# Second MLP: down product with activations stationary and weights moving, summed in PSUM by token; last norm on token rows

### Which function is being tuned?

```python
D_MODEL, D_MLP = 1024, 4096

def layer_norm(x, g, b):
    mu = jnp.mean(x, axis=-1, keepdims=True)
    var = jnp.mean(jnp.square(x - mu), axis=-1, keepdims=True)
    return (x - mu) * lax.rsqrt(var + LN_EPS) * g + b

def squared_relu_mlp(x, w1, w2):
    return jnp.square(jax.nn.relu(x @ w1)) @ w2

x = layer_norm(DEEPNORM_ALPHA * x + squared_relu_mlp(x, mlp_w1[1], mlp_w2[1]), ln2_g[1], ln2_b[1])
```

### Which lines change?

In the down stage the stationary operand is now a chunk of the hidden activations (128 features x 128 tokens) and the moving one a weight tile, 512 output columns at a time. The first 128 tokens (head) take three matmuls for each chunk and half; the other 40 (tail) have their high and low parts side by side in one stationary operand, so they take two. All 8 blocks sum into four PSUM banks, and the residual ZQ is added there once, by 16 fp32 matmuls with the identity. Tokens are now on the partitions, and the last norm is taken along the rows, with bn_stats and a table of gain and bias of 1 MB; the tail's goes first. The conversions of weights are spread over the four steps of the up stage. In `packed` the low-weight matmul streams 168 columns (NT1) instead of 256, in the second MLP and elsewhere.

```diff
+NTAIL = NT1 - P
+HW, LOW = 192, 256
...
+def later_tiles(b):
+
+    up = list(range(up_tile(b + 1), up_tile(b + 1) + 4)) if b < N_HB - 1 else []
+    both = up + list(range(down_tile(b), down_tile(b) + 4))
+    return [both[j * len(both) // 4:(j + 1) * len(both) // 4] for j in range(4)]
...
-        HIDQ = at("HIDQ", [P, 2, 4, 2 * NT1], o_y, F32R)
-        HB = at("HB", [P, 2, NT1], o_y + 10752)
-        HS = at("HS", [P, 2, NT1], o_y + 12096)
-        HR = at("HR", [P, 2, NT1], o_y + 13440)
-        YO = at("YO", [P, KC, NT1], o_y + 14784)
+        HIDQ = at("HIDQ", [P, 2, 4, 2 * HW], o_y, F32R)
+        HB = at("HB", [P, 2, NT1], o_y + 12288)
+        HS = at("HS", [P, 2, NT1], o_y + 13632)
+        HR = at("HR", [P, 2, NT1], o_y + 14976)
+        YA = at("YA", [P, 1024], o_y + 16320)
+        CL = at("CL", [NTAIL, 1024], e)
+        YC = at("YC", [NTAIL, 1024], e + 4096)
+        GB = at("GB", [P, 2, 1024], o_xs)
...
-            for t in range(T_O1 + 6, W_TILES):
+            for t in range(T_O1 + 6, T_M1 + 12):
                 weight(t)
-            for h in range(4):
-                sp.wait_ge(out_ready, 2 * h + 2)
-                sp.dma_start(io["y"][:, 2 * h:2 * h + 2, :], YO[:, 2 * h:2 * h + 2, :]).then_inc(stored_y, 16)
+
+            product_done(sp, ("o1", 7))
+            sp.dma_start(GB[:, :, :], io["gb"][:, :, :]).then_inc(gb_in, 16)
+            for t in range(T_M1 + 12, W_TILES):
+                weight(t)
+            for h in range(2):
+                sp.wait_ge(tail_out, h + 1)
+                sp.dma_start(io["y"][P:, 512 * h:512 * h + 512], YC[:, 512 * h:512 * h + 512]).then_inc(stored_y, 16)
+            for h in range(2):
+                sp.wait_ge(head_out, h + 1)
+                sp.dma_start(io["y"][0:P, 512 * h:512 * h + 512], YA[:, 512 * h:512 * h + 512]).then_inc(stored_y, 16)
...
-                    elif b_ + 1 < N_HB:
-                        w_high(up_tile(b_ + 1) + j)
                     else:
-                        w_high(down_tile(b_) + j)
+                        for t in lows[j][0:1]:
+                            w_high(t)
                     act.wait_ge(hr_ready, n + 1)
                     if b_ >= 2:
-                        product_done(act, ("dn1", b_ - 2, 7))
+                        act.wait_ge(down_mm, 4 * (b_ - 2) + j + 1)
                     act.activation(HIDQ[:, b_ % 2, j, 0:NT1], HR[:, n % 2, :], ACT.Copy).then_inc(hidq_hi, 1)
-                if 0 < b_ < N_HB - 1:
-                    for t in range(down_tile(b_), down_tile(b_) + 4):
-                        w_high(t)
-            ln_squares(5)
-            ln_root(5)
-            ln_affine(5, range(KC))
+                    if b_:
+                        for t in lows[j][1:]:
+                            w_high(t)
+
+            act.wait_ge(tail_mm, 1)
+            for h in range(2):
+                act.activation(CL[:, 512 * h:512 * h + 512], PS[HD:HD + NTAIL, 2 + h, :], ACT.Copy).then_inc(tail_low, 1)
+            act.wait_ge(tail_stats, 1)
+            act.activation(LNC[0:NTAIL, 2:3], LNC[0:NTAIL, 1:2], ACT.Sqrt, bias=EPSC[0:NTAIL, :]).then_inc(tail_root, 1)
+            act.wait_ge(head_stats, 1)
+            act.activation(LNA[:, 2:3], LNA[:, 1:2], ACT.Sqrt, bias=EPSC[:, :]).then_inc(head_root, 1)
...
-                dve.tensor_tensor(HIDQ[:, b_ % 2, j, NT1:], HR[:, n % 2, :], HIDQ[:, b_ % 2, j, 0:NT1].bitcast(F32),
+                dve.tensor_tensor(HIDQ[:, b_ % 2, j, HW:HW + NTAIL], HR[:, n % 2, P:], HIDQ[:, b_ % 2, j, P:NT1].bitcast(F32),
+                                  ALU.subtract)
+                dve.tensor_tensor(HIDQ[:, b_ % 2, j, LOW:LOW + P], HR[:, n % 2, 0:P], HIDQ[:, b_ % 2, j, 0:P].bitcast(F32),
                                   ALU.subtract).then_inc(hidq_lo, 1)
...
+            for o in (NT1, HW + NTAIL):
+                dve.memset(HIDQ[:, :, :, o:o + HW - NT1].rearrange("p a b f -> p (a b) f").bitcast(F32), 0.0).then_inc(pad_zero, 1)
...
+                    for t in lows[j][0:1]:
+                        w_low(t)
                     hidden_low_1(b_, j)
-                    w_low(up_tile(b_ + 1) + j if b_ + 1 < N_HB else down_tile(b_) + j)
-                if b_ == 0:
-                    for k in range(4):
-                        w_low(down_tile(0) + k)
-                if b_ == 1:
-                    dve.wait_ge(ln_z, 8 * 5)
-                if b_:
-
-                    add_all(("dn1", b_ - 1), 5 if b_ == N_HB else None, None,
-                            {2 * k + 1: down_tile(b_) + k for k in range(4)} if b_ < N_HB - 1 else None)
-            ln_center(5)
-            ln_root(5)
-            ln_scale(5, range(KC))
+                    for t in lows[j][1:]:
+                        w_low(t)
+
+            def token_stats(rows, halves, stats, small, done):
+
+                for h in range(2):
+                    if h == 0 or rows == P:
+                        halves(h)
+                    ins = dve.bn_stats(stats[0:rows, h, :], PS[0:P, h, :] if rows == P else CL[:, 512 * h:512 * h + 512])
+                link(ins)
+                dve.bn_aggr(small[0:rows, 0:2], stats[0:rows, :, :].rearrange("p a b -> p (a b)")).then_inc(done, 1)
+                dve.wait_ge(done, 1)
+
+            def token_root(rows, small, std):
+
+                def at_(i):
+                    return small[0:rows, i:i + 1]
+
+                dve.wait_ge(std, 1)
+                link(dve.reciprocal(at_(3), at_(2)))
+                link(dve.scalar_tensor_tensor(out=at_(4), in0=at_(1), scalar=EPS, in1=at_(3), op0=ALU.add, op1=ALU.mult))
+                link(dve.scalar_tensor_tensor(out=at_(5), in0=at_(4), scalar=-0.5, in1=at_(3), op0=ALU.mult, op1=ALU.mult))
+                link(dve.scalar_tensor_tensor(out=at_(6), in0=at_(5), scalar=1.5, in1=at_(3), op0=ALU.add, op1=ALU.mult))
+
+            def token_scaled(rows, src, dst, small, h):
+
+                f = slice(512 * h, 512 * h + 512)
+                return dve.scalar_tensor_tensor(out=dst[0:rows, f], in0=src, scalar=small[0:rows, 0:1], in1=GB[0:rows, 0, f],
+                                                op0=ALU.subtract, op1=ALU.mult)
+
+            def token_out(rows, dst, small, h, out):
+
+                f = slice(512 * h, 512 * h + 512)
+                dve.scalar_tensor_tensor(out=dst[0:rows, f], in0=dst[0:rows, f], scalar=small[0:rows, 6:7], in1=GB[0:rows, 1, f],
+                                         op0=ALU.mult, op1=ALU.add).then_inc(out, 1)
+
+            dve.wait_ge(gb_in, 16)
+            for h in range(2):
+                dve.wait_ge(tail_low, h + 1)
+                ins = dve.tensor_tensor(CL[:, 512 * h:512 * h + 512], CL[:, 512 * h:512 * h + 512], PS[0:NTAIL, 2 + h, :], ALU.add)
+            link(ins)
+            token_stats(NTAIL, lambda h: None, BNC, LNC, tail_stats)
+            for h in range(2):
+                ins = token_scaled(NTAIL, CL[:, 512 * h:512 * h + 512], YC, LNC, h)
+            link(ins)
+            token_root(NTAIL, LNC, tail_root)
+            for h in range(2):
+                token_out(NTAIL, YC, LNC, h, tail_out)
+            token_stats(P, lambda h: dve.wait_ge(half_mm, h + 1), BNA, LNA, head_stats)
+            for h in range(2):
+                ins = token_scaled(P, PS[:, h, :], YA, LNA, h)
+            link(ins)
+            token_root(P, LNA, head_root)
+            for h in range(2):
+                token_out(P, YA, LNA, h, head_out)
...
-                    order = ((0, 2 * NT1), (1, 256)) if k < nk - 1 or nk == 1 else ((1, 256), (0, 2 * NT1))
+                    order = ((0, 2 * NT1), (1, NT1)) if k < nk - 1 or nk == 1 else ((1, NT1), (0, 2 * NT1))
...
+            def tail(b_, k, h):
+                lhs = HIDQ[:, b_ % 2, k, P:LOW]
+                for a in range(2):
+                    last = pe.matmul(PS[:, 2 + h, :], lhs, ws(down_tile(b_) + k)[:, a, 512 * h:512 * h + 512],
+                                     start=(b_ + k + a == 0), stop=(b_ == N_HB - 1 and k == 3 and a == 1), skip_group_check=True)
+                return last
+
+            def head(b_, k, h):
+                for n, (a, low) in enumerate(((0, 0), (0, 1), (1, 0))):
+                    last = pe.matmul(PS[:, h, :], HIDQ[:, b_ % 2, k, LOW * low:LOW * low + P], ws(down_tile(b_) + k)[:, a, 512 * h:512 * h + 512],
+                                     start=(b_ + k + n == 0), stop=(b_ == N_HB - 1 and k == 3 and n == 2), skip_group_check=True)
+                return last
+
+            def residual():
+
+                pe.wait_ge(ln_z, 8 * 5)
+                for k in range(KC):
+                    o = k % 4 * P
+                    pe.matmul(PS[:, k // 4, o:o + P], ZQ[:, k, 0:P], IDN[:, :], start=False, stop=False, skip_group_check=True)
+                    pe.matmul(PS[0:NTAIL, 2 + k // 4, o:o + P], ZQ[:, k, P:NT1], IDN[:, :], start=False, stop=False,
+                              skip_group_check=True)
+
             for b_ in range(N_HB + 1):
                 for j in range(4 if b_ < N_HB else 0):
```

(89 more changed lines are left out.)

### What does the profiler show before the change?

One profiled execution on the slowest core, in us unless ns is written; L12 is line 12 of the kernel. 1 busy time (PEld: TensorE's weight loads), 2 busy tenths in 40 slices (PEclk: granted clock), 3 DMA queues, 4 the chain that ended last, 5 costly groups with the idle time before them and its releaser, 6 DMA issues.

```text
span 1149.0 us, 17613 instructions; the slowest of 8 cores (1140.9 to 1149.0 us)
## 1 busy us (share of the span) xinstructions
PE 1072.8 (93%) x7047; PEld 1020.3 (89%) x7047; DVE 620.7 (54%) x1314; ACT 454.1 (40%) x842; POOL 0.2 (0%) x4
## 2 busy tenths in 40 slices
PE   7999999989899999999999999999984997799996
PEld 6997788989799999999999999989973786799995
DVE  5337545356944333343434334587642338888986
ACT  4424533323643414242424242355232447535451
POOL 0000000000000000000000000000000000000000
PEclk9999999999989999999999999999995999999999
DMA  8603112250304424242424231131458445667730
GB/s 228 198 26 109 49 47 85 74 166 19 111 19 128 118 66 124 61 127 59 126 64 121 73 93 38 56 111 55 141 52 240 138 126 179 216 196 221 214 108 25
DMA packets 41873, 126.58 MB, mean 110 GB/s; under 512 B 8960, under 2 KB 13456, under 8 KB 41152
## 3 DMA queue, kind: packets, MB, share of 16 engines
q1 hardware_dynamic: 41216, 116.97, 34.9%
q10 hardware_dynamic: 576, 8.48, 2.8%
HBM read 121.88 MB, written 12.03 MB: 117 GB/s over the span
## 4 chain that ended last, share of the span: by engine, by line
PE 75%; DVE 9%; DMA 5%; issue 4%; ACT 3%; SPq 3%; ACTq 0%; DVEq 0%
PE PS L1615 53%; PE PS L1631 9%; PE PS L1649 5%; DMA WR<-in_w 4%; DVE WSA L1035 2%; PE PS L1979 1%; DMA out_c_p<-U 1%; PE PS L1922 1%; PE PS L1716 1%; PE PS L1767 1%; ACT HIDQ L1014 1%; DVE WSC L1035 1%; SPq L500 1%; PE PS L1967 1%; PE PS L1761 1%
## 5 line engine op out<-in xcount | busy, mean ns | idle before, releaser
L1615 PE MATMUL PS<-XS,WSB 128*128 128x324 f32 x1920 | 294.6, 314 | 5.1 <-DVE XS L1187 3.4
L1615 PEld LDWEIGHTS PS<-XS,WSB 128*128 128x128 f32 x1920 | 289.7, 190 | 7.2 <-DVE WSA L1035 3.7
L1615 PE MATMUL PS<-XS,WSA 128*128 128x324 f32 (+4 forms) x1488 | 260.7, 334 | 8.9 <-DVE XS L1054 8.3
L1615 PEld LDWEIGHTS PS<-XS,WSA 128*128 128x128 f32 x1488 | 242.6, 193 | 20.8 <-issue 10.1
L1615 PE MATMUL PS<-HID,WSA 128*128 128x324 f32 x1152 | 173.2, 310 | 1.7 <-DVE Z L1194 1.7
L1615 PEld LDWEIGHTS PS<-HID,WSA 128*128 128x128 f32 x1152 | 170.6, 188 | 2.4 <-DVE Z L1194 2.4
L1194 DVE TENSOR_TENSOR Z<-Z,PS 128x324 f32<-128x324 f32 x144 | 70.0, 491 | 125.6 <-PE PS L1615 100.9
L1035 DVE TENSOR_TENSOR WSA<-WR,WSA 128x1024 fp32r<-128x1024 f32 x95 | 115.7, 1221 | 31.2 <-ACT WSA L634 31.0
L634 ACT ACTIVATE WSA<-WR 128x1024 fp32r<-128x1024 f32 x94 | 97.0, 1049 | 86.1 <-PE PS L1615 43.7
L808 ACT ACTIVATE RT<-PS 128x324 f32<-128x324 f32 x64 | 28.2, 440 | 224.6 <-PE PS L1615 224.6
L1278 DVE TENSOR_TENSOR HID<-ST,HID 128x324 fp32r<-128x324 f32 x64 | 31.8, 496 | 140.5 <-ACT HID L817 140.4
(11 more groups left out here) (249 smaller groups left out, 1039.0 us busy)
## 6 DMA issues: line engine op xcount, KB each, us to landing
WR<-in_w SPq DMA_DIRECT2D x179, 512.0 KB, 4.1
out_d_ks<-in_cache_d_k ACTq DMA_DIRECT2D x8, 510.0 KB, 4.9
out_d_vs<-in_cache_d_v ACTq DMA_DIRECT2D x8, 510.0 KB, 6.0
TH<-in_th SPq DMA_DIRECT2D x10, 320.0 KB, 5.4
TBD<-in_tbd SPq DMA_DIRECT2D x3, 1024.0 KB, 8.9
TBS<-in_tbs SPq DMA_DIRECT2D x8, 320.0 KB, 3.6
KCD<-in_kc SPq DMA_DIRECT2D x4, 640.0 KB, 7.5
VCD<-in_vc SPq DMA_DIRECT2D x5, 512.0 KB, 10.2
```

The costliest lines, as they stand in the source:

```text
L1615: last = pe.matmul(unit_bank(key)[:, 0:w], ws(t)[:, a, o:o + P], src[:, b_, k, c0:c0 + w], start=(k == 0 and n == 0), stop=(k == nk - 1 an ...
```

### What were the times without the change?

| what | value |
|---|---|
| time, median of 3 | 1147.89 us (1147.16 to 1150.6) |
| profiled execution | 1150.84 us, span of its slowest core 1149.0 us |
| busy: TensorE matmul / weight load / VectorE / ScalarE | 93% / 89% / 54% / 40% |
| TensorE in 1060 to 1080 us | 18.65 us of 20, 135 matmuls |
| VectorE in 1060 to 1080 us | 17.86 us of 20 |
| ScalarE in 1060 to 1080 us | 10.28 us of 20 |
| DMA in 1060 to 1080 us | 73% of the 16 engines, 217 GB/s |
| granted TensorE clock in 1060 to 1080 us | 1.00 |
| TensorE in 1140 to 1149 us | 0.82 us of 9 |

### What happened to the run time?

The edit saved 1.2% of the run time.

The kernel with the change takes 1136.21 us (median), against 1147.89 us in the runs that stand above; the ratio of the two kernels' runs is 0.9883, with a 95% interval of 0.9848 to 0.9919, so it is faster by 0.8 to 1.5%, which is 9 to 17 us. The forecast was 1134 us. Runs in which one die was disturbed are left out of all times and ratios here.

A forecast was written before the change was run, and what follows sets the result against it. The prediction took TensorE to set the pace in the second MLP. Last matmul some 7 us earlier and end -5 gave -12, narrower matmuls -2: 1134 us, range 1124 to 1143.

The forecast's parts named there:

- TensorE waits for vector adds in the second MLP, and the change ends that: Second MLP: TensorE sets the pace but waits 9.6 us in all for the vector adds of ZQ; these waits mostly go.
- Relief of 18 us (10 in steady blocks, 8 around the first), with 3 us back while the first weights are converted: Second MLP: vector waits mostly vanish, -18 us, with about 3 us back while VectorE converts the first weights.
- Down costs 7 us more, at 0.24 us for a matmul of 512 columns: Down stages: 40 matmuls of 512 columns take 9.65 us a block instead of 8.8, +7 us.
- The residual costs 4 us: Second MLP: adding the residual through 16 fp32 matmuls costs about +4 us.
- 356 narrower matmuls save 6 ns each: Low-weight matmuls of 168 instead of 256 columns: weight loads overlap only in part, so 6 ns each, -2 us.
- the proportional saving: Low-weight matmuls: saving follows the columns, up to 38 ns each in the prediction, 13 us in a follow-up's rival; no chance given.
- the slow mode: Matmuls under 256 columns leave the one-pass rate, 0.315 us a product: +69 us, near 1203 us; slower overall given 0.09.
- The end shrinks from 13 to 8 us: Behind the last down matmul: statistics, root, four scaled passes of 0.6 us each and the store, -5 us.
- the theory: Forecast for the adds put back: VectorE's chain reaches about 18.5 us a block, the kernel 5 to 8 us slower.

The follow-up runs named there:

- the rewriting alone: The kernel after, with both weight conversions put back behind the low part of the hidden activations in VectorE's up step; 1133.08 us, ratio 0.9888 to the kernel before.

### Why the prediction came out near, and where its terms were off

The main cause of the measured gain (11.7 us between the medians): in the second MLP of the kernel before, VectorE's own chain of work set the length of a block. It took 19.36 us (17.25 busy, 1.7 waiting for ScalarE) where TensorE needs 17.45 us for the same matmuls when nothing holds it, and the change takes the 16 adds of the down stage off VectorE, which leaves 12.8 us. TensorE then runs without a gap, at 17.60 us a block. Two runs show it from both sides. With 16 adds a block put back on VectorE, on spare memory, the changed kernel took 1143.04 us and was 9 us slower by the ratios; most of that was lost at the start of the MLP, where TensorE waited 4.6 us for VectorE's results, and late blocks went to 18.65 us. And the kernel before, with nothing but a weight conversion moved into a wait of 0.41 us on VectorE, took 1135.25 us, ratio 0.9893 against the 0.9883 of the whole change.

The Trainium skill ("Perfetto Trace Analysis", section "Identifying the Most-Contended Engine") has the engine with the highest occupancy optimised first, and judges TensorE by its weight loads. Over the whole span of the kernel before that was TensorE, with 89% against 54% for VectorE, and in a steady block of this stage it was TensorE still, if barely: 17.48 us of loads against 17.25 on VectorE, of 19.36. The time went by VectorE's chain, as the runs above show; what the occupancies leave out is the 1.7 us a block that VectorE spent waiting in its own order of work.

Step by step:

- *TensorE waits for vector adds in the second MLP, and the change ends that.* Right. The prediction put it down to the adds of ZQ, as the table of waits does. That is where the wait shows; what made it was the sum of all that VectorE does in a block, conversions and waits for ScalarE included. With six banks for results instead of three in the kernel before, a steady block kept 19.32 us and the wait only moved; the 3.2 us that the trace shows as won lie at the start of the MLP.
- *Relief of 18 us (10 in steady blocks, 8 around the first), with 3 us back while the first weights are converted.* The 18 was about right, the 3 us back did not come. On the median of the eight cores the MLP became 10.3 us shorter although down and residual cost 8.7 us more and its first up stage, at a lower granted clock, 0.8 us; the narrower matmuls of the other seven up stages gave 1.3 us. So the relief was 10.3 + 8.7 + 0.8 - 1.3 = 18.5 us, some 11 of them in steady blocks, and in the first blocks, too, TensorE shows no wait. On the slowest core of the kernel before it was more, because after its waits in the first down stage forty matmuls ran at a granted clock of 0.63 and took 8.25 us instead of 5.88.
- *Down costs 7 us more, at 0.24 us for a matmul of 512 columns.* Too high: they stand 0.227 us apart, 9.09 us a block instead of 8.75, 2.7 us over eight blocks. The rate of 0.47 ns a column, from matmuls of 452 columns in an early stage, does not carry over.
- *The residual costs 4 us.* It took 5.98 us. Sorted by the shape of their stationary operand the same sixteen matmuls took 3.75 us, so the missing 2 us were the price of taking turns.
- *356 narrower matmuls save 6 ns each.* Right for one matmul: a pair of 336 and 168 columns takes 266 ns (8.51 / 32), one of 336 and 256 took 272. Put back to 256 columns, the block grew by 0.16 us and the kernel's time did not move measurably (1133.47 us). In the first up stage the sign was the other one: with 168 columns it took 12.4 us on the median core and with 256 it took 11.2, at a higher granted clock. Neither the proportional saving, 13 us, nor the slow mode that the prediction named as its strongest other side, 69 us more, came about. The Trainium skill ("TensorE: Matmul & The Clock Gate", section "LDWEIGHTS (loading the stationary operand)") gives a weight load as its columns divided by 1.2 in ns, 107 ns for 128 columns. The trace fits that rule as a lower bound for a narrow matmul, by an estimate: matmuls of 324 columns stand 153 ns apart, so the wide one of a pair is worth some 158 ns, which leaves about 108 for the one of 168 columns and 113 for the one of 256; the record of the load itself lasts 188 ns there.
- *The end shrinks from 13 to 8 us.* It shrank from 12.9 to 9.3. A pass over 512 columns takes 0.75 us and two of them 1.41, against 0.6 for each in the forecast, and the head waits 1.7 us for VectorE to be done with the 40 tail tokens. This is read from the two traces; no run changed the end alone.

The sum itself had a slip. The terms as written, +7, +4, -18 and +3, give -4 us up to the last matmul, not the 7 us that the prediction went on with; with -5 and -2 they make -11 and 1137 us, where it said 1134. And 88 columns fewer at 0.47 ns are 41 ns, where it said 38; no term rests on that.

The terms' errors had opposite signs. Relief and wide matmuls together came out 7.8 us better than forecast; the residual and the end were 3.4 us worse, the first stage's clock 0.8 and the narrow matmuls 0.7. On the median core the MLP and the end together are 13.9 us shorter, while the medians of the whole kernel differ by 11.7. The interval of the ratio covers 9 to 17 us, so the runs do not resolve that remainder. That the forecast of 1134 us lies so close to 1136.21, closer than its terms lie to theirs, is in part luck.

### What carries over to other kernels?

Before an engine's wait is put down to what it waits for, follow the engine that releases it through one period of the loop: here VectorE had 17.25 us of work and 1.7 us of waiting in 19.36, and six banks for TensorE instead of three left a steady block at 19.32. Then look for the cheapest way below the other engine's time. Moving one instruction into a short wait did as much as rewriting the product. The two do not add up: with both the ratio is 0.9883, with the move alone 0.9893 and with the rewriting alone 0.9888, since TensorE's own 17.5 us a block is the next limit. And look at the start of a loop by itself: with 16 adds a block put back on VectorE, 7.4 of the 9.9 us that the MLP lost were lost before the third up stage, at the start of the MLP, and not in the steady blocks that the theory was made for.

### What did the runs show of the hardware that was not expected?

Full fp32 matmuls whose stationary operands took turns between 128 and 40 columns cost 0.374 us each (5.98 / 16); sorted into eight and eight of equal shape they cost 0.234 (3.75 / 16). The turns also switch between two PSUM banks; that alone costs nothing in the down stage, where two matmuls into one bank and three into another, all with 128 stationary columns, keep their 0.227 us. With turns, the load of the 40 columns begins together with the matmul in the trace, as these lines of the kernel after show, and is not done ahead of it:

```profile
1006.59 0.15 PEld L2115 LDWEIGHTS PS<-IDN,ZQ 128*40 128x40 f32 x2
1006.59 0.41 PE L2115 MATMUL PS<-IDN,ZQ 128*40 128x128 f32 x2
```

Why the load does not begin earlier at a change of shape was not tested.

The first up stage of the second MLP runs at a lowered clock behind the norm, and it ran lower with narrower matmuls. Over the median cores it took 12.4 to 12.8 us in the four kernels that stream 168 columns with the low weight (granted clock 0.65 to 0.75 over their cores) and 11.2 to 12.0 us in the four that stream 256 (0.73 to 0.85), although a pair of matmuls with 168 columns takes 6 ns less at full clock. Each kernel was profiled once, so this is seen and not tested.
